# Depthwise convolution on TensorE: 16 channels by 8 phases per group instead of 32 by 4

**Profiler page.** The page is one execution under the profiler, slowest core; times in us unless marked ns, Lnnn a source line. Parts: engine busy times, 40 slices in busy tenths (PEclk is TensorE's granted clock), DMA queues, the critical chain, the costliest instruction groups (busy, mean ns, idle before and its releaser), DMA issues.

```text
span 1611.4 us, 29767 instructions; the slowest of 8 cores (1592.3 to 1611.4 us)
## 1 busy us (share of the span) xinstructions
PE 1550.6 (96%) x10436; PEld 912.4 (57%) x10436; DVE 617.7 (38%) x1072; ACT 561.9 (35%) x1163; POOL 204.5 (13%) x319
## 2 busy tenths in 40 slices
PE   3899999999999989999999999999999999999997
PEld 2555555566555657765555566666666666665443
DVE  2665433664442445545244432222222222222253
ACT  3555655674545345544133311111111111111222
POOL 0001000451441101111110000001010100101000
PEclk9999999999999999999999999999999999999999
DMA  8933531567787967879788343434343343536772
GB/s 213 269 90 55 90 66 32 136 132 146 154 166 164 191 113 133 144 133 178 145 149 141 52 112 61 78 60 75 63 71 68 63 76 60 98 66 130 158 247 93
DMA packets 69244, 188.18 MB, mean 117 GB/s; under 512 B 12368, under 2 KB 22864, under 8 KB 64336
## 3 DMA queue, kind: packets, MB, share of 16 engines
q0 software_dynamic: 39824, 118.51, 44.8%
q1 hardware_dynamic: 29280, 67.79, 13.2%
HBM read 278.86 MB, written 22.54 MB: 187 GB/s over the span
## 4 chain that ended last, share of the span: by engine, by line
PE 83%; DMA 10%; ACT 2%; DVE 2%; issue 2%; SPq 1%; POOL 0%; DVEq 0%; ACTq 0%; POOLq 0%
PE dps L660 79%; DMA hgrn_s<-S0f 4%; DMA wu<-wt 1%; DMA xr<-x 1%; DMA U<-uph 1%; DMA xt<-xprev 1%; DMA xt<-x 1%; ACT xs L964 1%; PE asc L660 0%; PE aav L660 0%; SPq L1664 0%; DMA S0f<-shgrn 0%; PE sav L660 0%; DVE xs L1243 0%; PE ssc L820 0%
## 5 line engine op out<-in xcount | busy, mean ns | idle before, releaser
L660 PE MATMUL dps<-hT,wu 128*128 128x384 bf16 (+2 forms) x5376 | 925.5, 327 | 1.4 <-DVE qT L1300 0.9
L660 PEld LDWEIGHTS dps<-hT,wu 128*128 128x128 bf16 x5376 | 515.7, 98 | 350.2 <-issue 9.8
L1161 ACT ACTIVATE gt<-dps,cols 128x384 f32<-128x384 f32 x144 | 83.7, 581 | 464.4 <-PE dps L660 464.4
L1578 POOL DMA_DIRECT2D wu<-wt x136 | 74.0, 545 | 960.0 <-PE dps L660 833.9
L1505 DVE SCALAR_TENSOR_TENSOR tt<-gt,dps 128x384 f32<-128x384 f32 x96 | 53.3, 555 | 262.6 <-PE dps L660 262.6
L660 PE MATMUL dps<-wu,merged 128*128 128x512 bf16 x576 | 126.3, 383 | 2.0 <-DVE xr L1514 2.0
L660 PEld LDWEIGHTS dps<-wu,merged 128*128 128x128 bf16 x576 | 56.7, 99 | 71.4 <-issue 4.7
L1503 DVE SCALAR_TENSOR_TENSOR acc<-gt,dps 128x384 f32<-128x384 f32 x48 | 26.6, 555 | 145.7 <-PE dps L660 145.7
L660 PE MATMUL dps<-wu,hT 128*128 128x512 bf16 x288 | 68.4, 393 | 4.3 <-DVE hT L1261 2.1
L660 PE MATMUL dps<-ob,wu 128*128 128x384 bf16 x384 | 70.3, 326 | 0.0
L660 PE MATMUL dps<-aconv,wu 128*128 128x384 bf16 x384 | 70.3, 326 | 0.0
(11 more groups left out here) (197 smaller groups left out, 1562.3 us busy)
## 6 DMA issues: line engine op xcount, KB each, us to landing
wu<-wt POOLq DMA_DIRECT2D x136, 512.0 KB, 6.5
wu<-w_proj POOLq DMA_DIRECT2D x48, 256.0 KB, 5.6
xt<-x SPq DMA_DIRECT2D x9, 1024.0 KB, 8.2
xr<-x SPq DMA_DIRECT2D x9, 1024.0 KB, 8.9
xt<-xprev SPq DMA_DIRECT2D x8, 1024.0 KB, 7.1
S0f<-shgrn SPq DMA_DIRECT2D x32, 256.0 KB, 3.2
hgrn_s<-S0f SPq DMA_DIRECT2D x32, 256.0 KB, 3.5
wu<-w_kv POOLq DMA_DIRECT2D x16, 512.0 KB, 8.5
```

Source lines behind the costliest of these rows:

```text
L660: ins = e.matmul(out=out, lhsT=l, rhs=r, start=(i == 0), stop=(i == n - 1))
L1161: e.activation(out=gt[n % 2], in_=dps[bank_of[d_no[s]]][:, 0:384], func=AF.Tanh, scale=0.5, bias=cols[:, C_BGATE + i * 16 + f:C_BGATE + i ...
L1578: e.dma_start(out=view, in_=src).then_inc(sem, 16)
```

**Starting point.**

- time, median of 3 runs: 1615.99 us (1605.04 to 1772.73)
- the profiled execution: time: 1612.99 us
- the profiled execution: span of the slowest core: 1611.4 us
- spans of the 8 cores: 1592.3 to 1611.4 us
- PE busy: 1550.6 us (96%), 10,436 matmuls
- VectorE / ScalarE busy: 617.7 us (38%) / 561.9 us (35%)
- share of PE in the chain that ended last: 83%
- convolution matmuls, 256 columns, x288: 37.8 us busy
- convolution matmuls, 32 columns, x288: 12.2 us busy

**Reference program.**

```python
def causal_dwconv(u, tail, w, b):            # width 31, one filter per channel, 1024 channels
    up = jnp.concatenate([tail, u], axis=1)  # tail: the 30 tokens before u
    y = lax.conv_general_dilated(up, w[:, None, :], window_strides=(1,), padding='VALID',
                                 dimension_numbers=('NWC', 'WIO', 'NWC'), feature_group_count=D_CONV)
    return y + b, up[:, -CONV_TAIL:]
...
    u = c_val * jax.nn.sigmoid(c_glu)
    dc, new_tail = causal_dwconv(u, conv_tail, conv_w, conv_b)
    a = jax.nn.silu(layernorm(dc, ln_conv_g, ln_conv_b)) * jax.nn.silu(c_silu)
    pA = a @ w_conv_out
```

**Change tried.** The channels form 64 groups of 16, and the partitions hold 16 channels by 8 phases. The 31 taps then need 5 matrices instead of 9. Two such groups (a pair) share one bank and one `CV` step: each is 5 matmuls with 128 columns and 5 with 16 columns. ScalarE reads each group by itself, because the bias is one per partition and group. `ST` and the VectorE steps of the layer norm take a pair at a time, and `LF` adds the two halves. The tails of the samples, before a part of `U`, are loaded into a tile `Ut` in a layout that is contiguous in memory, and the taps go through a load of their own on the GpSimd queue, as bfloat16. The moves into and out of the phase layout are 8 per 128 channels instead of 4, each half as large.

```diff
-NG, PH, NQ = 32, 4, 9
-MP, MS = TP // PH, LS // PH
+NG, PH, NQ = 64, 8, 5
+GC, NPAIR = P // PH, NG // 2
+MP = TP // PH
+MN = MP + NSEQ
...
-    U = rv.at("U", (P, NG, 160 + TAIL // PH + MP), BF16)
+    U = rv.at("U", (P, NG, NSEQ + TAIL // PH + MP), BF16)
+    Ut = rv.at("Ut", (P, NG, 4 * NSEQ), BF16)
...
 # TensorE, CV
-                group(out[:, 0:MP], [(w(q), U[:, g, 160 + q:160 + q + MP]) for q in range(NQ)])
-                group(out[:, MP:MP + 32], [(w(q), U[:, g, 16 * q:16 * q + 32]) for q in range(NQ)]).then_inc(d_pe, 1)
+                for u in range(2):
+                    gg, c0 = 2 * g + u, MN * u
+                    group(out[:, c0:c0 + MP], [(w(NQ * u + q), U[:, gg, NSEQ + q:NSEQ + q + MP]) for q in range(NQ)])
+                    xs_ = [Ut[:, gg, NSEQ * q:NSEQ * (q + 1)] for q in range(4)] + [U[:, gg, 0:NSEQ]]
+                    ins = group(out[:, c0 + MP:c0 + MN], [(w(NQ * u + q), xs_[q]) for q in range(NQ)])
+                ins.then_inc(d_pe, 1)
 # TensorE, ST
-                e.wait_ge(cv_act, 2 * g + 2)
-                e.matmul(out=st1[:, 0:MP + 32], lhsT=bones, rhs=dcb[:, g, :], start=(g == 0), stop=(g == NG - 1))
-                e.matmul(out=st2[:, 0:MP + 32], lhsT=bones, rhs=sqc[g % 2], start=(g == 0), stop=(g == NG - 1)).then_inc(st_pe, 1)
+                e.wait_ge(cv_act, g + 1)
+                e.matmul(out=st1[:, 0:2 * MN], lhsT=bones, rhs=dcb[:, 2 * g:2 * g + 2, :].rearrange("p u m -> p (u m)"), start=(g == 0), stop=(g == NPAIR - 1))
+                e.matmul(out=st2[:, 0:2 * MN], lhsT=bones, rhs=sqc[g % 2].rearrange("p u m -> p (u m)"), start=(g == 0), stop=(g == NPAIR - 1)).then_inc(st_pe, 1)
 # ScalarE, CV
-                e.activation(out=dcb[:, g, :], in_=dps[bank_of[d_no[s]]][:, 0:MP + 32], func=AF.Identity, bias=bias).then_inc(cv_act, 1)
-                e.activation(out=sqc[g % 2], in_=dps[bank_of[d_no[s]]][:, 0:MP + 32], func=AF.Square, bias=bias).then_inc(cv_act, 1)
+                for u in range(2):
+                    gg, ps = 2 * g + u, dps[bank_of[d_no[s]]][:, MN * u:MN * (u + 1)]
+                    bias = cvc[:, V_B + gg:V_B + gg + 1]
+                    e.activation(out=dcb[:, gg, :], in_=ps, func=AF.Identity, bias=bias)
+                    ins = e.activation(out=sqc[g % 2][:, u, :], in_=ps, func=AF.Square, bias=bias)
+                ins.then_inc(cv_act, 1)
 # ScalarE, LN
-                e.activation(out=dcb[:, g, :], in_=xh[g % 2], func=AF.Silu, scale=cvc[:, V_LNG + g:V_LNG + g + 1], bias=cvc[:, V_LNB + g:V_LNB + g + 1]).then_inc(ln_act, 1)
+                for u in range(2):
+                    gg = 2 * g + u
+                    ins = e.activation(out=dcb[:, gg, :], in_=xh[g % 2][:, u, :], func=AF.Silu, scale=cvc[:, V_LNG + gg:V_LNG + gg + 1], bias=cvc[:, V_LNB + gg:V_LNB + gg + 1])
+                ins.then_inc(ln_act, 1)
 # VectorE, WB: taps and mask in bfloat16, two groups of 5 matrices in one operation
-                e.tensor_tensor(out=Wq[g % 3], in0=wv.unsqueeze(2).to_broadcast([P, NQ, 32, PH]), in1=mk.unsqueeze(1).unsqueeze(3).to_broadcast([P, NQ, 32, PH]), op=ALU.mult).then_inc(wb_dve, 1)
+                e.tensor_tensor(out=Wq[g % 3], in0=wv.unsqueeze(2).to_broadcast([P, 2 * NQ, GC, PH]), in1=mkb.unsqueeze(1).unsqueeze(3).to_broadcast([P, 2 * NQ, GC, PH]), op=ALU.mult).then_inc(wb_dve, 1)
 # loads on the GpSimd queue
-                    e.dma_start(out=U[:, :, 0:8 * NSEQ], in_=stail_d.rearrange("g p x -> p g x")).then_inc(u_tail, 16)
+                    e.dma_start(out=Ut, in_=stail_d.rearrange("p (g x) -> p g x", g=NG)).then_inc(u_tail, 16)
+            elif kind == "CL":
+                e.wait_ge(N_dve, 18)
+                e.wait_ge(X_pe, 2 * NSEQ)
+                e.dma_start(out=taps, in_=taps_d[:, :]).then_inc(taps_in, 16)
 # moves on the SyncE queue
-                for i in range(4):
-                    e.dma_start(out=U[:, 4 * c + i, 128:160 + TAIL // PH + MP], in_=uph[c % 2][32 * i:32 * i + 32, :, :]).then_inc(u_in[c % 2], 16)
+                for i in range(8):
+                    e.dma_start(out=U[:, 8 * c + i, :], in_=uph[c % 2][GC * i:GC * i + GC, :, :]).then_inc(u_in[c % 2], 16)
...
-                for i in range(4):
-                    e.dma_start(out=anat[32 * i:32 * i + 32, c, :, :], in_=dcb[:, 4 * c + i, :]).then_inc(a_in[c % 2], 16)
+                for i in range(8):
+                    e.dma_start(out=anat[GC * i:GC * i + GC, c, :, :], in_=dcb[:, 8 * c + i, :]).then_inc(a_in[c % 2], 16)
```

More of the change, by code:

```diff
@@ L28 @@
 K_IDENT, K_MPR, K_MSM, K_SEL, K_RST, K_QM = 0, 128, 256, 384, 400, 400 + T
-NG, PH, NQ = 32, 4, 9
-MP, MS = TP // PH, LS // PH
-V_ONES, V_MASK, V_B, V_LNG, V_LNB, V_W = 0, 128, 160, 192, 224, 256
-NCONV = 256 + NG * NQ * PH
+NG, PH, NQ = 64, 8, 5
+GC, NPAIR = P // PH, NG // 2
+MP = TP // PH
+MN = MP + NSEQ
+V_ONES, V_MASK, V_B, V_LNG, V_LNB = 0, 128, 144, 208, 272
+NCONV = 336
+NTAPS = NG * NQ * PH
 NCONST = 400 + T + P
@@ L49, in build_program @@
     sconv_d = din("sconv", (NSEQ, 30, 1024))
-    stail_d = din("stail", (NG, P, 8 * NSEQ))
+    stail_d = din("stail", (P, NG * 4 * NSEQ))
     cvc_d = din("cvc", (P, NCONV))
+    taps_d = din("taps", (P, NTAPS))
     shg_d = din("shgrn", (2, NSEQ, P, 4 * P))
@@ L292, in build_program @@
     k_left = [(c,) for c in range(8)]
-    for g in range(NG):
+    for g in range(NPAIR):
         after(len(dense) + 1, "ST", g)
-        if g + 2 < NG:
+        if g + 2 < NPAIR:
             after(len(dense), "WB", g + 2)
@@ L471, in build_program @@
     rv = Region(113, 149)
-    U = rv.at("U", (P, NG, 160 + TAIL // PH + MP), BF16)
-    uph = [rv.at("uph%d" % i, (P, PH, 32 + TAIL // PH + MP), BF16) for i in range(2)]
+    U = rv.at("U", (P, NG, NSEQ + TAIL // PH + MP), BF16)
+    Ut = rv.at("Ut", (P, NG, 4 * NSEQ), BF16)
+    uph = [rv.at("uph%d" % i, (P, PH, NSEQ + TAIL // PH + MP), BF16) for i in range(2)]
     ufp_s = rv.at("ufp_s", (P, 8, P), F32)
-    anat = Region(131, 149).at("anat", (P, 8, PH, MP + 32), BF16)
+    anat = Region(131, 149).at("anat", (P, 8, PH, MN), BF16)
     rv = Region(194.9375, 202.6875)
@@ L480, in build_program @@
     rv = Region(149, 185)
[L481 to L488, removed]
+    dcb = rv.at("dcb", (P, NG, MN), BF16)
+    Wq = [rv.at("Wq%d" % i, (P, 2 * NQ, GC, PH), BF16) for i in range(2)]
+    Wq.append(Region(50, 52.5).at("Wq2", (P, 2 * NQ, GC, PH), BF16))
+    sqc = [rv.at("sqc%d" % i, (P, 2, MN), BF16) for i in range(2)]
+    xh = [rv.at("xh%d" % i, (P, 2, MN), F32) for i in range(2)]
+    mu = rv.at("mu", (P, MN), F32)
+    msq = rv.at("msq", (P, MN), F32)
+    rstd = rv.at("rstd", (P, MN), F32)
     bones = rv.at("bones", (P, P), BF16)
     cvc = rv.at("cvc", (P, NCONV), F32)
+    taps = rv.at("taps", (P, NTAPS), BF16)
+    mkb = rv.at("mkb", (P, GC), BF16)
     memT = Region(14, 22).at("memT", (P, KC, 256), BF16)
@@ L566, in build_program @@
     lf_dve, lf_act, ln_dve, ln_act, cs_act, am_dve, cvi_dve = S("lf_dve"), S("lf_act"), S("ln_dve"), S("ln_act"), S("cs_act"), S("am_dve"), S("cvi_dve")
-    u_tail, cvc_in, conv_out, cso_out = S("u_tail"), S("cvc_in"), S("conv_out"), S("cso_out")
+    u_tail, cvc_in, taps_in, conv_out, cso_out = S("u_tail"), S("cvc_in"), S("taps_in"), S("conv_out"), S("cso_out")
     aqs_act, k_act, ke_dve, t_act, ae_dve, aq_act = S("aqs_act"), S("k_act"), S("ke_dve"), S("t_act"), S("ae_dve"), S("aq_act")
@@ L602, in bank_free @@
         if s[0] == "CV":
-            return cv_act, 2 * s[1] + 2
+            return cv_act, s[1] + 1
         if s[0] == "CS":
@@ L714, in front @@
                 e.wait_ge(u_tail, 16)
-                e.wait_ge(u_in[g // 4 % 2], 64 * (g // 8 + 1))
+                e.wait_ge(u_in[g // 4 % 2], 128 * (g // 8 + 1))
                 w = lambda q: Wq[g % 3][:, q, :, :].rearrange("p c r -> p (c r)")
-                group(out[:, 0:MP], [(w(q), U[:, g, 160 + q:160 + q + MP]) for q in range(NQ)])
-                group(out[:, MP:MP + 32], [(w(q), U[:, g, 16 * q:16 * q + 32]) for q in range(NQ)]).then_inc(d_pe, 1)
+                for u in range(2):
[4 more added lines that the diff above has]
+                ins.then_inc(d_pe, 1)
             elif kind == "ST":
@@ L1060, in front @@
                 g = s[1]
-                bias = cvc[:, V_B + g:V_B + g + 1]
                 e.wait_ge(d_pe, d_no[s] + 1)
@@ L1067, in front @@
                     e.wait_ge(st_pe, g - 1)
-                e.activation(out=dcb[:, g, :], in_=dps[bank_of[d_no[s]]][:, 0:MP + 32], func=AF.Identity, bias=bias).then_inc(cv_act, 1)
-                e.activation(out=sqc[g % 2], in_=dps[bank_of[d_no[s]]][:, 0:MP + 32], func=AF.Square, bias=bias).then_inc(cv_act, 1)
+                for u in range(2):
[4 more added lines that the diff above has]
+                ins.then_inc(cv_act, 1)
             elif kind == "LF":
-                e.wait_ge(lf_dve, 3)
+                e.wait_ge(lf_dve, 5)
                 e.activation(out=rstd, in_=msq, func=AF.Ln, bias=EPS).then_inc(lf_act, 1)
@@ L1100, in front @@
                 if n == 0:
```

(72 more changed lines are left out.)

**Estimate beforehand.** TensorE was taken to bound the kernel, busy through nearly the whole convolution stage. Shorter matmuls save 10 to 13 us, waits for ScalarE return 9 us, leaving 2 to 4 us: 1606 us, range 1594 to 1618 us.

**Effect.** Change in run time: +1.2%.

The kernel after took 1628.56 us (median of 6 runs) against 1605.01 us for the kernel before. The ratio is 1.0125, with a 95% interval of 1.0100 to 1.0151: about 20 us slower.

A forecast was written before the change was run, and what follows sets the result against it.

The forecast's parts named there:

- The matmuls: Convolution stage: a pair takes at most 1.0 us, nearer 0.87, against 1.29 us per group; saves 10 to 13 us.
- Part of it comes back as a wait for ScalarE: Where two convolution groups stand together: TensorE waits about 1.1 us in each of 8 places, 9 us in all.
- the other work of the stage: Weight building, layer norm and the moves back: claimed to be off the path, with no time given.
- The reasons given: At adjacent convolution groups: sigmoid passes set ScalarE's start, its four operations end near 582.3, TensorE arrives about 0.8 us earlier.
- The step that failed: First key step: wait for moved input stays about as long; more, smaller moves and taps load against contiguous tails load.
- The way named to a slower time: Doubled moves land later in an already full DMA phase, ScalarE stands longer at the first key step: 1618 us.

**Why the prediction was wrong.**

The forecast was 1606 us, no change, in a range of 1594 to 1618 us. Measured were 1628.56 us against 1605.01 us, and the ratio is 1.0125, 1.25% slower.

**The main cause** is the queue of SyncE ahead of the convolution stage. The change moves each 128 channels into the phase layout in eight DMAs instead of four, and the issue of a move took that queue about 0.6 us with 37 KB as with 74 KB. The state loads of the recurrence stand behind them, are issued later, take longer to land (10.2 us instead of 4.3 in the place looked at, beside three weight loads), and let ScalarE and then TensorE wait: 13.4 us per core in the mean instead of 3.2. With four larger moves in the kernel after, the time fell from 1.25% to 0.38% over the kernel before; with the four moves of the kernel before merely cut into eight, and nothing else of the change, it rose by 0.72%, or 11.6 us, with a packet count that hardly changed.

**The matmuls: right.** The forecast was 0.87 to 1.0 us for a pair instead of 1.29 us, 10 to 13 us in 32 steps. Over the whole stage the convolution matmuls went from 40.4 to 27.8 us in the mean over the cores, so a pair takes 0.87 us and 12.6 us are taken out of TensorE's work.

**Part of it comes back as a wait for ScalarE: right in kind.** Forecast were waits of 1.1 us in each of 8 places, 9 us in all, and 2 to 4 us left. The stage is 4.2 us shorter in the mean. Seven places had new waits of 0.56 to 1.53 us, 7.0 us in all; the eighth, at the first key step, had one before too. All waits for the squares rose from 2.86 to 8.94 us in the mean over the cores, by 6.1 us where 9 were counted; 0.9 us of waits for tap matrices and 1.4 us in the other work of the stage, which the forecast had at nothing, took the rest. So the sum came out near the forecast partly by luck. The reasons given held: 0.3 us for the two added operations, and the rest for TensorE's coming 0.8 us earlier to a place that ScalarE's sigmoid passes hold. With ScalarE reading each bank in two operations instead of four, four such waits fell by 0.3 to 0.6 us and were still 0.50 to 0.95 us, and the time was the same (ratio 1.0120).

**The step that failed** is the sentence that more and smaller moves and a taps load stand against a contiguous load of the tails, so that the wait at the first key step stays about as long. It weighed the moves only by when their own data land, and that part held: ScalarE's waits for the moved input were 4.6 us in the mean before and 4.1 us after. What it left out, and so put at nothing, is what stands behind the moves in the same queue: 28 of the 32 added issues lie ahead of the stage, about 17 us of SyncE's time, among state loads, memory loads and the constants load. The measured price ahead of the stage is 18.4 us: 10.2 us more of waiting behind the state loads, 7.0 us behind the constants load, and 1.2 us beside them. The way named to a slower time, 1618 us by doubled moves landing later, had the right part of the change and the wrong path.

**The second part of the loss** is the constants load. In the kernel after, VectorE waits 12.5 us for it and TensorE 7.0 us behind that. Issued before the sixth block of moves instead of behind it, it cost VectorE no wait, and the kernel stood 0.78% over the one before instead of 1.25%. Its landing has two more influences, each measured with four moves in place of eight: with the tails back in small packets VectorE's wait for the constants fell from 12.5 to 0.5 us, but the taps were late in their place; with three quarters of the taps loaded later it fell to 5.8 us. Neither changed the time beyond its interval, so how the last 0.3 to 0.4% divides between the two loads stays open. The Trainium skill's page "DMA: Bandwidth & Descriptors", section "Queues, rings and completion order", says that a DMA engine takes turns between its queues packet by packet. That fits the landings here: against small packets in GpSimd's queue the second memory block of SyncE landed 10.5 us after its issue in the mean over the cores, against large ones 23.5 us. The arbitration itself is seen in no trace of this case.

**What to carry to other kernels.**

When a change multiplies DMAs, count the issues on the queue that carries them and look at what is issued next in it, before looking at the bytes: here 0.6 us more, four times per block of 128 channels, on a queue with a just-in-time stream behind it, cost 11.6 us by itself, where the rebuilt stage gave 4.2 us. The stage to price is the one in which the new DMAs are issued, not the one whose arithmetic changes. And before counting a shorter burst of matmuls as gain, see whether the engine that must follow is already there on time: in the kernel before ScalarE's square ended only 0.14 us ahead of the statistics matmul where two convolution groups stood together, and at such places a faster TensorE waited.

**What the runs showed of the hardware.**

The issue time of a move did not follow its size: the median of a core was 590 to 608 ns for 74 KB in the kernel before, 592 to 606 ns for 37 KB in the kernel after, and 579 to 595 ns with the moves of before cut in half. But loads and stores of 256 KB of the state took 0.34 and 0.38 us to issue, so the move from tile to tile was the dearer one here, though it carries less.

A stall costs more than its length. In the kernel after TensorE stood idle for 11.57 us before 484.43 us, and the next 16 matmuls took 4.32 us where 16 of the same shape take 2.60 to 2.76 us elsewhere. The windows of that core show the granted clock beside it (stretch, length, busy us of each engine, then the clock, the DMA share and GB/s):

```profile
470.00:473.00 3.00, 2.85 (x23) 1.58 (x20) 0.44 (x1) 1.07 (x4) 1.38 (x3) 1.00 0.63 43
478.00:484.40 6.40, 0.00 (x0) 0.01 (x1) 0.00 (x0) 1.21 (x3) 0.00 (x0) 0.50 0.77 191
484.40:486.00 1.60, 1.57 (x6) 0.74 (x7) 0.00 (x0) 0.70 (x2) 0.00 (x0) 0.50 0.78 182
488.80:491.00 2.20, 2.20 (x19) 1.38 (x16) 1.29 (x2) 1.92 (x4) 0.86 (x1) 1.00 0.64 214
```

The granted clock was 1.00 (2.4 GHz) before the wait, 0.50 (1.2 GHz) while TensorE stood idle and when the sixteen matmuls began, and 1.00 again from 488.8 us. That is 1.6 to 1.7 us for this one wait, on top of its 11.6 us.

Writing the tap matrices from bfloat16 did not make VectorE faster per column in this form, in which both inputs are repeated by broadcast: 1351 ns for 1,152 columns from float32 before, 1484 ns for 1,280 columns all in bfloat16 after, 1.17 and 1.16 ns each.
